# Decay branch reordered, its head outputs moved beside the next head, and the modulation product in 32-bit matmuls on four column groups

## The chip, the core and the metric

The kernel runs on one core of a Trainium2 chip. The metric is the device time of one execution in microseconds; lower is better. Inside the core five engines run side by side, each through a list of instructions of its own in order: TensorE (PE; PEld are its weight loads), VectorE (DVE), ScalarE (ACT), GpSimd (POOL), and SyncE (SP), which issues DMA transfers. They wait for one another with semaphores only.

## What is computed

Two transformer blocks, one after the other, on 512 tokens of width 1024. The change touches three places.

The decay branch (an mLSTM) of the first block:

```python
qk = silu(causal_conv(concat([ml_q, ml_k]), conv_w, conv_b)); mq, mk = split(qk)
w   = exp(d - m_t)                        # d from running sums of log-sigmoid(f) and from i
sc  = einsum('bhtd,bhsd->bhts', qc, kc) * w
h_c = (sc @ vc + ...) / max(abs(den), exp(-m_t))
hm  = rmsnorm(h_c, ml_norm_g)             # per head of 256
y_ml = merge_heads(hm) * sigmoid(ml_o)
... gates[:, :, 1] * (y_ml @ w_ml_proj)
```

The kernel does it for all 512 tokens at once, without the carried state.

The modulation vectors of the second block, for two conditions (c and c_ctx):

```python
mod   = silu(c)     @ w_mod + b_mod       # 1024 x 6144
mod_c = silu(c_ctx) @ w_mod + b_mod
```

They are needed only from the second block on, so their 24 groups of 256 columns are worked off between the heads of the first block.

## The kernel before

**The weight stream.** All weights come as 408 chunks of 128 x 1024 32-bit words (512 KB), in one fixed order (`stream_plan`). SP loads chunk c into `raw[c % 4]`. ScalarE rounds it to a high part (`split_high`, L214), GpSimd subtracts to a low part (`split_low`, L220). TensorE multiplies high by high, high by low and low by high in the fast reduced format (fp32r), three matmuls for one (`tile_unit` L240 to L242: 24 matmuls of 512 columns for a chunk; `rows_unit` L276 to L278: the same with tokens as the stationary side). The load of chunk c waits until the low part of chunk c - 4 is made (`load_chunks`); the high part waits until TensorE has used chunk c - 4. ScalarE splits some three chunks ahead of TensorE. The signal `used` is raised by the last matmul of a chunk.

**Banks.** PSUM has eight banks of 128 x 512. `emptied(b)` waits for whoever reads what was last put into bank b; `slot_bank` gives a chunk bank c % 4.

**The modulation.** Group j is two chunks. `mod_units` (L358) runs, for each of eight row blocks, one matmul with four stationary columns (high and low part of the two activations, `crhs`) and one with two, over 256 columns. `mod_copy` (L377) copies four rows to SBUF, `mod_turn` (L383) turns them with two small matmuls, `mod_add` (L388) adds high and low. Groups 0 to 7 stand in the stick-breaking heads between the sums and the y product, 8 to 11 in the decay heads, 12 to 15 in the out stage of the decay branch, 16 to 19 beside the cross queries, 20 to 23 in the cross-attention heads.

**The decay branch.** `ml_in_pe` (L603): the gate tiles i and f, then the values (eight chunks, all into banks 0 to 3, both halves), then sixteen tiles of queries and keys, then eight transposes of gate rows into banks 4 and 5. `ml_in_act` copies each query or key tile to a padded buffer (`pad`, two of them, L647; the copy of tile i waits for convolution i - 2), and `ml_in_dve` runs the four taps (L689, L692) and the silu product (L700). Before that VectorE makes the gate rows with two scans (L675 to L683). `ml_head_pe`, `ml_head_act` and `ml_head_dve` run once for each of four heads: running maximum (L707), scores (L713), weights, a gate tile into bank 0, sums (L723), a modulation group, a gate tile into bank 1. `ml_out_pe`, `ml_out_act` and `ml_out_dve` then go over the four heads once more: scale by the root of the mean square (L822), eight transposes (L797), gain and output gate (L829), high part (L809), low part (L834), with a modulation group beside each head. `ml_proj` follows in eight tiles.

SP's list stands in order too: all chunk loads, and between them the inputs of the next stages.

Of the kernel before, what the change touches and what calls it, by code (L numbers as in the profile page):

```python
# [4 lines left out]
F32 = mybir.dt.float32  # L5
# [37 lines left out]
        ("filt_b1", 1), ("filt_b2", 1), ("freq", 1)]  # L43
# [77 lines left out]
def program(nc, t):  # L121
# [63 lines left out]
    crhs = place("crhs", 206.5, [P, KT, 4], F32R)  # L185
# [3 lines left out]
    cact, csg = (small[:, i:i + 16].rearrange("p (k w) -> p k w", w=2) for i in (184, 200))  # L189
    gsc = small[:, 100:148]  # L190
# [3 lines left out]

    def load_chunks(q, upto):
# [13 lines left out]
    def split_high(q, n=1):  # L209
        for c in range(at_chunk["hi"], min(at_chunk["hi"] + n, TOTAL)):  # L210
            q.wait_ge(*raw_in[c % SLOTS].at(*NAMES[c]))
            if c >= SLOTS:
                q.wait_ge(*used.at(*NAMES[c - SLOTS]))
            q.e.activation(whi[c % SLOTS][:], raw[c % SLOTS][:], ACT.Copy).then_inc(*hi_made.up(*NAMES[c]))  # L214
            at_chunk["hi"] += 1

    def split_low(q):
        for c in range(TOTAL):
# [139 lines left out]
    def mod_units(q, j, b):  # L358
        e = q.e
        for c in range(2):  # L360
            wh, wl = begin("mod", j, c)
            q.wait_ge(*set_dve.at("c"))
            q.wait_ge(*lo_made.at("mod", j, c))
# [3 lines left out]
            for n in range(4):  # L367
                k, w = 4 * c + n, slice(n * 256, (n + 1) * 256)
                e.matmul(bank[b][0:4, 0:256], crhs[:, k, :], wh[:, w], start=(k == 0), stop=False, skip_group_check=True)
                i = e.matmul(bank[b][0:2, 0:256], crhs[:, k, 0:2], wl[:, w], start=False, stop=(k == KT - 1), skip_group_check=True)  # L370
            i.then_inc(*used.up("mod", j, c))

    def mod_copy(q, j, b):
# [3 lines left out]
        q.e.tensor_copy(mod_row_of(j)[0:4, :], bank[b][0:4, 0:256]).then_inc(*mod_dve.up("row", j))  # L377

    def mod_turn(q, j, b):
        q.wait_ge(*got["consts"].at("in"))  # L380
        q.wait_ge(*mod_dve.at("row", j))
        for i in range(2):
            ins = q.e.matmul(bank[b][:, 256 + 4 * i:260 + 4 * i], mod_row_of(j)[:, i * P:(i + 1) * P], ident[:, 0:4], start=True, stop=True)  # L383
        ins.then_inc(*mod_pe.up("turned", j))

    def mod_add(q, j, b):
        q.wait_ge(*mod_pe.at("turned", j))
        q.e.tensor_reduce(mod[:, 2 * j:2 * j + 2, :], bank[b][:, 256:264].rearrange("p (t s w) -> p t w s", t=2, s=2),  # L388
                          AX, ALU.add).then_inc(*mod_dve.up("added", j))
# [3 lines left out]
    def setup_act(q):  # L393
        q.wait_ge(*got["cols"].at("in"))
        q.e.activation(csg, cin, ACT.Sigmoid).then_inc(*set_act.up("sigmoid"))
        q.wait_ge(*set_dve.at("silu"))
        q.e.activation(crhs[:, :, 0:2], cact, ACT.Copy).then_inc(*set_act.up("hi"))

    def setup_dve(q):
        q.wait_ge(*set_act.at("sigmoid"))  # L400
        q.e.tensor_tensor(cact, csg, cin, ALU.mult).then_inc(*set_dve.up("silu"))
        q.wait_ge(*set_act.at("hi"))
        q.e.tensor_tensor(crhs[:, :, 2:4], cact, crhs[:, :, 0:2].bitcast(F32), ALU.subtract).then_inc(*set_dve.up("c"))
# [188 lines left out]
    hst = place("ml_hst", 152.25, [P, TT, ML_HD])  # L592
    rows = [place(f"ml_row{i}", 156.25 + 2 * i, [P, S]) for i in range(2)]
    ml_sig, ml_prod = [place(f"ml_sig{i}", 162.25 + 2 * i, [P, S]) for i in range(2)], place("ml_prod", 166.25, [P, S])
    mhi, mlo = place("ml_yhi", 104, [P, KT, S], F32R), place("ml_ylo", 136, [P, KT, S], F32R)
    acol = small[:, 0:16].rearrange("p (t h) -> p t h", t=TT)
    gcol = small[:, 16:32].rearrange("p (t h) -> p t h", t=TT)
# [3 lines left out]
    def ml_in_pe(q):  # L601
        for name in (("wi",), ("wf",)):
            tile_unit(q, name, slot_bank(*name), hhi, hlo)  # L603
        for half in range(2):
# [4 lines left out]
        for b, src, what in ((4, r_i, "i"), (5, r_t, "t")):  # L609
            q.wait_ge(*emptied(b))  # L610
            fill(b, "ml cols", what)
            q.wait_ge(*ml_dve.at("rows"))
            for tt in range(TT):
                i = q.e.transpose(bank[b][:, tt * P:(tt + 1) * P], src[:, tt * P:(tt + 1) * P], ident)
            i.then_inc(*ml_pe.up("cols", what))

    def ml_in_act(q):
# [15 lines left out]
        for half in range(2):  # L633
            split_high(q, 4)
            q.wait_ge(*used.at("mv", half, 3))
            for tt in range(TT):
                e.activation(mv[:, tt, 2 * half:2 * half + 2, 0:ML_HD], bank[tt][:].rearrange("p (h d) -> p h d", h=2),
                             ACT.Copy).then_inc(*ml_act.up("v", half, tt))
                take(ml_act, "mv", half, "rows", tt)
# [14 lines left out]
        q.wait_ge(*ml_pe.at("cols", "i"))  # L654
        e.activation(acol, bank[4][:].rearrange("p (t c) -> p t c", t=TT)[:, :, 0:ML_HEADS], ACT.Copy).then_inc(*ml_act.up("acol"))
        take(ml_act, "ml cols", "i")
        q.wait_ge(*ml_pe.at("cols", "t"))
# [1750 lines left out]
```

## Time and profile before

| | us |
|---|---|
| median of 3 runs | 2425.56 (2425.03 to 2426.66) |
| the profiled execution, its own time | 2425.49 |
| its span from first to last instruction | 2423.5 |
| TensorE busy | 2256.3 (93%) |
| ScalarE, VectorE, GpSimd busy | 895.1, 815.4, 991.3 |
| granted TensorE clock, mean | 0.967 of full speed |

The profile is of one execution. The granted clock is a share of 2.4 GHz; TensorE has two levels, 2.4 and 1.2 GHz, and a stretch between shows the mean. A row of the timeline has start, duration, engine, line of the kernel, operation, tile written and tiles read, and, in brackets, how long the engine stood idle before it and what ended that.

### The profile page before, as it was taken

To read this page: it belongs to the slowest core of one execution; us is meant where nothing else is said; L and a number is where in the kernel's file an instruction comes from. 1 tells how busy PE (TensorE), PEld (TensorE's weight loads), DVE (VectorE), ACT (ScalarE), POOL (GpSimd) and SP (SyncE) were. 2 spreads that over 40 slices of the span, in tenths; PEclk is the share of its full clock that TensorE was granted. 3 is DMA by queue.
4 is the path that set the end of the run, shared out by engine and by line. 5 is a ranking of instruction groups with operands and counts; after the bars stand their busy time and mean duration, and the time that the engine had idled before them with its cause. 6 is when DMAs were issued, how large, how long until landed. Compare 5 with 4: busy or idle time off the path is not lost.

```text
span 2423.5 us, 24419 instructions
## 1 busy us (share of the span) xinstructions
PE 2256.3 (93%) x10216; PEld 1813.6 (75%) x10216; DVE 815.4 (34%) x1108; ACT 895.1 (37%) x1288; POOL 991.3 (41%) x412
## 2 busy tenths in 40 slices
PE   6999999989789899999999988977699998999997
PEld 4877778777567777778888865865588886788886
DVE  3013322492430343533012036365632233633201
ACT  4236553344434444344224232333332223433321
POOL 3434444443445554344444422431334432444441
PEclk8999999999889899999999998998999999999999
DMA  4322233232324433323223221231223322323331
GB/s 148 101 87 87 93 99 96 88 95 79 96 78 148 124 120 96 130 86 114 96 96 96 96 79 65 74 136 35 68 90 96 96 78 70 105 96 96 105 96 44
DMA packets 61987, 228.75 MB, mean 94 GB/s; under 512 B 6996, under 2 KB 7380, under 8 KB 61366
## 3 DMA queue, kind: packets, MB, share of 16 engines
q1 hardware_dynamic: 61878, 227.19, 29.3%
q8 instruction: 81, 1.33, 0.2%
q14 instruction: 28, 0.23, 0.0%
HBM read 225.06 MB, written 2.10 MB: 94 GB/s over the span
## 4 chain that ended last, share of the span: by engine, by line
PE 85%; DVE 9%; ACT 4%; issue 1%; DMA 0%; POOL 0%; DVEq 0%; ACTq 0%
PE bank L240 15%; PE bank L241 15%; PE bank L242 15%; PE bank L1159 4%; PE bank L1161 4%; PE bank L1160 4%; DVE ml_acc L692 2%; PE bank L258 2%; PE bank L259 2%; PE bank L260 2%; PE bank L276 2%; PE bank L278 2%; PE bank L277 2%; PE bank L299 2%; PE bank L481 1%
## 5 line engine op out<-in xcount | busy, mean ns | idle before, releaser
L220 POOL TENSOR_TENSOR wlo<-raw,whi 128x1024 fp32r<-128x1024 f32 x408 | 991.1, 2437 | 1397.7 <-ACT whi L214 1397.5
L214 ACT ACTIVATE whi<-raw 128x1024 fp32r<-128x1024 f32 x408 | 426.0, 1054 | 513.1 <-PE bank L1161 205.4
L240 PE MATMUL bank<-hhi,whi 128*128 128x512 f32 x1440 | 569.7, 396 | 4.6 <-DVE gu L2035 2.0
L241 PE MATMUL bank<-hlo,whi 128*128 128x512 f32 x1440 | 564.0, 392 | 0.0
L242 PE MATMUL bank<-hhi,wlo 128*128 128x512 f32 x1440 | 563.8, 392 | 0.0
L240 PEld LDWEIGHTS bank<-hhi,whi 128*128 128x128 f32 x1440 | 272.7, 189 | 65.4 <-issue 7.9
L242 PEld LDWEIGHTS bank<-hhi,wlo 128*128 128x128 f32 x1440 | 272.4, 189 | 57.6
L241 PEld LDWEIGHTS bank<-hlo,whi 128*128 128x128 f32 x1440 | 272.6, 189 | 57.4 <-issue 1.5
L1159 PE MATMUL bank<-ff_uhi,whi 128*128 128x512 f32 x256 | 100.0, 391 | 0.0
L1160 PE MATMUL bank<-ff_ulo,whi 128*128 128x512 f32 x256 | 99.6, 389 | 0.0
L1161 PE MATMUL bank<-ff_uhi,wlo 128*128 128x512 f32 x256 | 99.6, 389 | 0.0
L258 PE MATMUL bank<-hhi,whi 128*128 128x512 f32 x128 | 53.4, 418 | 27.3 <-DVE hlo L335 13.1
L1159 PE MATMUL bank<-ffn_hi,whi 128*128 128x512 f32 x176 | 68.9, 391 | 0.0
L1160 PE MATMUL bank<-ffn_lo,whi 128*128 128x512 f32 x176 | 68.5, 389 | 0.0
L1161 PE MATMUL bank<-ffn_hi,wlo 128*128 128x512 f32 x176 | 68.5, 389 | 0.0
L1234 DVE TENSOR_TENSOR resid<-bank,resid 128x512 f32<-128x512 f32 x16 | 11.1, 692 | 162.4 <-PE bank L1161 162.4
L692 DVE SCALAR_TENSOR_TENSOR ml_acc<-ml_pad,cols,ml_acc 128x512 f32<-128x512 f32 x48 | 64.5, 1343 | 1.7
L1954 DVE SCALAR_TENSOR_TENSOR resid<-bank,mod,resid 128x512 f32<-128x512 f32 x16 | 12.0, 751 | 156.0 <-PE bank L1161 115.8
L276 PE MATMUL bank<-whi,hhi 128*128 128x512 f32 (+1 forms) x160 | 59.1, 369 | 3.1 <-ACT ml_i L625 1.5
L278 PE MATMUL bank<-wlo,hhi 128*128 128x512 f32 (+1 forms) x160 | 58.9, 368 | 0.0
L277 PE MATMUL bank<-whi,hlo 128*128 128x512 f32 (+1 forms) x160 | 58.9, 368 | 0.0
L1914 ACT ACTIVATE gate<-bank 128x512 f32<-128x512 f32 x32 | 19.1, 598 | 106.9 <-PE bank L242 106.9
(460 smaller groups left out, 3576.3 us busy)
## 6 DMA issues: line engine op xcount, KB each, us to landing
raw<-in_stream_dram SPq DMA_DIRECT2D x408, 512.0 KB, 3.5
x<-in_xT_dram SPq DMA_DIRECT2D x4, 512.0 KB, 5.2
resid<-in_xT_dram SPq DMA_DIRECT2D x1, 2048.0 KB, 7.7
out_dram<-result SPq DMA_DIRECT2D x4, 512.0 KB, 2.7
na_bias<-in_rpb_dram SPq DMA_DIRECT2D x1, 1792.0 KB, 7.4
x_mem<-in_memT_dram SPq DMA_DIRECT2D x1, 1024.0 KB, 4.9
ctx<-in_ctxT_dram SPq DMA_DIRECT2D x1, 1024.0 KB, 9.8
consts<-in_consts_dram SPq DMA_DIRECT2D x1, 704.0 KB, 10.8
```

What stands on the lines that cost most here:

```text
L214: q.e.activation(whi[c % SLOTS][:], raw[c % SLOTS][:], ACT.Copy).then_inc(*hi_made.up(*NAMES[c]))
L220: q.e.tensor_tensor(wlo[c % SLOTS][:], raw[c % SLOTS][:], whi[c % SLOTS][:].bitcast(F32), ALU.subtract).then_inc(*lo_made.up(*NAMES[c]))
L240: e.matmul(out, wh[:, w], hi[:, k, 0:cols], start=(k == 0), stop=False)
L241: e.matmul(out, wh[:, w], lo[:, k, 0:cols], start=False, stop=False)
L242: i = e.matmul(out, wl[:, w], hi[:, k, 0:cols], start=False, stop=(k == KT - 1))
L276: e.matmul(out, hi[:, k, tok], wh[:, w], start=(k == 0), stop=False)
L277: e.matmul(out, lo[:, k, tok], wh[:, w], start=False, stop=False)
L278: i = e.matmul(out, hi[:, k, tok], wl[:, w], start=False, stop=(k == KT - 1))
L692: e.scalar_tensor_tensor(acc[p][:], pad[p][:, tap:tap + S], col("conv_w", i + 16 * tap), acc[p][:], ALU.mult, ALU.add).then_inc(*ml_dve.up ...
L1159: e.matmul(bank[b][:], wh[:, w], hi[:, k, :], start=(k == 0), stop=False)
L1160: e.matmul(bank[b][:], wh[:, w], lo[:, k, :], start=False, stop=False)
L1161: i = e.matmul(bank[b][:], wl[:, w], hi[:, k, :], start=False, stop=(k == nk - 1))
```

## The change

**Modulation.** The chunks of the modulation are no longer split: ScalarE and GpSimd skip them (`is_split`), and the load of the chunk four places later waits until TensorE has used them. `mod_units` makes eight 32-bit matmuls for a group in place of sixteen fp32r ones: the stationary side is 32 columns (two activations and whatever stands beside them), and the four row blocks of a chunk go to four groups of 32 columns, that is to PSUM partitions 0, 32, 64 and 96. `mod_copy` copies all 128 rows, `mod_turn` multiplies with a selection matrix `mod_sel` (a new column block of the constants) that adds the four groups, `mod_add` becomes a copy.

**Order.** In `ml_in_pe` queries and keys come before the values. The gate columns become eight small 32-bit matmuls into bank 7, between keys and values. The second half of the values goes to banks 4 to 7. ScalarE copies the values last. A head waits for the values that it needs before its sums.

**Head outputs.** Head h's scaling, transposes, gain and split move into head h + 1 (`ml_normalise`, `ml_turn_pe`, `ml_rows`, `ml_high`, `ml_low`), with the root taken per head; only the last head's is left to the out stage, with groups 12 to 15 around it. All heads' rows have buffers of their own.

```diff
     def load_chunks(q, upto):
             if c >= SLOTS:
-                q.wait_ge(*lo_made.at(*NAMES[c - SLOTS]))
+                q.wait_ge(*(lo_made if is_split(c - SLOTS) else used).at(*NAMES[c - SLOTS]))
...
     def mod_units(q, j, b):
         for c in range(2):
-            wh, wl = begin("mod", j, c)
+            slot = CHUNK_OF["mod", j, c] % SLOTS
+            begin("mod", j, c)
             q.wait_ge(*set_dve.at("c"))
-            q.wait_ge(*lo_made.at("mod", j, c))
+            q.wait_ge(*raw_in[slot].at("mod", j, c))
...
             for n in range(4):
-                k, w = 4 * c + n, slice(n * 256, (n + 1) * 256)
-                e.matmul(bank[b][0:4, 0:256], crhs[:, k, :], wh[:, w], start=(k == 0), stop=False, skip_group_check=True)
-                i = e.matmul(bank[b][0:2, 0:256], crhs[:, k, 0:2], wl[:, w], start=False, stop=(k == KT - 1), skip_group_check=True)
+                at = CACT_AT + 2 * (4 * c + n)
+                i = e.matmul(bank[b][32 * n:32 * n + 32, 0:256], small[:, at:at + 32], raw[slot][:, n * 256:(n + 1) * 256], start=(c == 0), stop=(c == 1),
+                             skip_group_check=True)
             i.then_inc(*used.up("mod", j, c))
...
     def ml_in_pe(q):
         for name in (("wi",), ("wf",)):
             tile_unit(q, name, slot_bank(*name), hhi, hlo)
+        for name in CONV:
+            tile_unit(q, name, slot_bank(*name), hhi, hlo)
+        q.wait_ge(*emptied(7))
+        fill(7, "ml cols")
...
+                i = q.e.matmul(bank[7][:, at:at + ML_HEADS], src[:, tt * P:(tt + 1) * P], ident[:, 0:ML_HEADS], start=True, stop=True)
+        i.then_inc(*ml_pe.up("cols"))
         for half in range(2):
             for n in range(4):
-                rows_unit(q, ("mv", half, n), 0, TT, hhi, hlo, 2 * n, 512)
-        for name in CONV:
-            tile_unit(q, name, slot_bank(*name), hhi, hlo)
...
+                rows_unit(q, ("mv", half, n), 4 * half, TT, hhi, hlo, 2 * n, 512)
...
     def ml_head_pe(q, h):
         tile_unit(q, ("gate1", 2 * h), 0, hhi, hlo)
+        q.wait_ge(*ml_act.at("v", h // 2, TT - 1))
...
         mod_units(q, 8 + h, 2)
+        if h:
+            ml_turn_pe(q, h - 1)
         tile_unit(q, ("gate1", 2 * h + 1), 1, hhi, hlo)
         mod_turn(q, 8 + h, 2)
...
     def ml_head_act(q, h):
...
-        split_high(q, 3)
+        ms = ssq.rearrange("p (t h) -> p t h", t=TT)[:, :, h]
+        q.wait_ge(*ml_act.at("square", h, TT - 1))
+        e.activation(ms, ms, ACT.Sqrt, bias=epsc, scale=1.0 / ML_HD).then_inc(*ml_act.up("root", h))
+        split_high(q, 2)
+        if h:
+            ml_high(q, h - 1)
+        split_high(q)
...
     def ml_head_dve(q, h):
             take(ml_dve, "ml scores", h, c)
+        if h:
+            ml_normalise(q, h - 1)
         for i in range(TT):
...
         mod_copy(q, 8 + h, 2)
+        if h:
+            ml_rows(q, h - 1)
+            ml_low(q, h - 1)
         mod_add(q, 8 + h, 2)
...
     def ml_out_pe(q):
-        for h in range(ML_HEADS):
-            j = 12 + h
-            mod_units(q, j, h % 2)
...
+        mod_units(q, 12, 2)
+        mod_units(q, 13, 1)
+        ml_turn_pe(q, ML_HEADS - 1)
+        mod_turn(q, 12, 2)
+        mod_units(q, 14, 2)
+        mod_turn(q, 13, 1)
+        mod_units(q, 15, 1)
+        mod_turn(q, 14, 2)
+        mod_turn(q, 15, 1)
...
     def ml_out_act(q):
+        split_high(q, 4)
+        ml_high(q, ML_HEADS - 1)
+        split_high(q, 4)
...
     def ml_out_dve(q):
+        ml_normalise(q, ML_HEADS - 1)
+        mod_copy(q, 12, 2)
+        ml_rows(q, ML_HEADS - 1)
+        mod_add(q, 12, 2)
+        mod_copy(q, 13, 1)
+        ml_low(q, ML_HEADS - 1)
...
     def stream_plan():
-    for half in range(2):
-        rows(("mv", half), "w_in", mv + half * 512, 512)
     for i in range(8):
         tile(("mq", i), "w_in", mq + i * P)
     for i in range(8):
         tile(("mk", i), "w_in", mk + i * P)
+    for half in range(2):
+        rows(("mv", half), "w_in", mv + half * 512, 512)
```

## Rows read from the trace of the kernel before

**Rows 1.** The page: the chain that ended last, by engine.

```profile
PE 85%; DVE 9%; ACT 4%; issue 1%; DMA 0%; POOL 0%; DVEq 0%; ACTq 0%
```

**Rows 2.** Stages: us, busy (times) of PE PEld DVE ACT POOL, clock, DMA share, GB/s.

```profile
451.00:539.00 88.00, 88.00 (x392) 72.71 (x391) 76.47 (x72) 38.53 (x55) 41.96 (x16) 1.00 0.29 90
539.00:554.40 15.40, 7.48 (x20) 4.04 (x19) 9.18 (x17) 6.62 (x14) 1.69 (x2) 0.67 0.11 34
554.40:640.00 85.60, 85.60 (x408) 67.20 (x406) 17.31 (x65) 42.15 (x107) 33.45 (x15) 1.00 0.27 81
640.00:684.40 44.40, 20.19 (x116) 15.92 (x115) 31.91 (x42) 15.48 (x20) 22.23 (x10) 0.70 0.41 129
684.40:731.00 46.60, 46.60 (x198) 38.44 (x199) 10.65 (x17) 14.89 (x18) 20.13 (x8) 0.96 0.20 58
```

**Rows 3.** Waits of TensorE: total us, times, longest.

```profile
PE bank L797 <- DVE ml_hst L822: 22.6, 4, 8.4
```

**Rows 4.** Timeline of the out stage: two scalings on VectorE, GpSimd's splits.

```profile
642.55 7.92 DVE L822 TENSOR_SCALAR ml_hst<-ml_hm,small 128x256 f32<-128x256 f32 x4
...
659.23 1.13 DVE L822 TENSOR_SCALAR ml_hst<-ml_hm,small 128x256 f32<-128x256 f32 x4
...
636.19 14.13 POOL L220 TENSOR_TENSOR wlo<-raw,whi 128x1024 fp32r<-128x1024 f32 x6 [10.93 <-ACT whi L214]
```

**Rows 5.** Timeline, first stick-breaking head: first load of a group, first behind it.

```profile
182.65 0.09 PEld L369 LDWEIGHTS bank<-whi,crhs 128*4 128x4 f32 x1
...
184.51 0.30 PEld L490 LDWEIGHTS bank<-sb_att,sb_kv 128*128 128x128 f32 x2
```

**Rows 6.** Timeline, decay head 3: ten 32-bit products, and the next load.

```profile
627.92 4.31 PEld L723 LDWEIGHTS bank<-ml_v,ml_p 128*128 128x128 f32 x20
...
632.26 0.09 PEld L369 LDWEIGHTS bank<-whi,crhs 128*4 128x4 f32 x1
```

**Rows 7.** Timeline, neighbourhood attention: from 64 columns back to 128.

```profile
1614.88 1.28 PEld L1762 LDWEIGHTS bank<-na_pt,na_nvst 128*64 128x64 f32 x12 [1.04 <-ACT na_pt L1804]
1616.33 0.19 PEld L1616 LDWEIGHTS bank<-hy_zh,whi 128*128 128x128 f32 x1 [0.17 <-issue]
```

**Rows 8.** Timeline, cross queries, head 1: TensorE's wait for ScalarE's square.

```profile
760.77 0.73 PEld L299 LDWEIGHTS bank<-mem_sq,ones 128*128 128x128 f32 x4 [1.83 <-ACT mem_sq L291]
```

**Rows 9.** Page: the two split groups, and the chunk loads (median us to landing).

```profile
L220 POOL TENSOR_TENSOR wlo<-raw,whi 128x1024 fp32r<-128x1024 f32 x408 | 991.1, 2437 | 1397.7 <-ACT whi L214 1397.5
L214 ACT ACTIVATE whi<-raw 128x1024 fp32r<-128x1024 f32 x408 | 426.0, 1054 | 513.1 <-PE bank L1161 205.4
...
raw<-in_stream_dram SPq DMA_DIRECT2D x408, 512.0 KB, 3.5
```

**Rows 10.** Timeline, first stick-breaking head: the wait for VectorE's masking.

```profile
177.42 0.30 PEld L479 LDWEIGHTS bank<-consts 128*128 128x128 f32 x2 [2.36 <-DVE sb_sp L535]
```

**Rows 11.** Timeline: gate rows, a pair of convolutions, ScalarE's copy of a tile.

```profile
402.79 0.69 ACT L623 ACTIVATE ml_f<-bank,cols 128x512 f32<-128x512 f32 x1 [4.38 <-PE bank L242]
...
416.57 0.69 DVE L683 TENSOR_TENSOR ml_t<-ml_t,ml_f 128x512 f32<-128x512 f32 x1
...
529.61 0.69 DVE L700 TENSOR_TENSOR ml_qk<-ml_acc,ml_csig 128x512 f32<-128x512 f32 x1
...
538.18 0.60 ACT L647 ACTIVATE ml_pad<-bank 128x512 f32<-128x512 f32 x1 [1.23 <-PE bank L242]
...
540.86 0.68 DVE L700 TENSOR_TENSOR ml_qk<-ml_acc,ml_csig 128x512 f32<-128x512 f32 x1
```

**Rows 12.** Timeline: first load of decay head 3, and of its gate tile.

```profile
617.39 0.30 PEld L707 LDWEIGHTS bank<-ml_f,consts 128*128 128x128 f32 x2
...
622.57 0.19 PEld L240 LDWEIGHTS bank<-hhi,whi 128*128 128x128 f32 x1
```

**Rows 13.** Timeline: eight transposes of gate rows behind the last key tile.

```profile
537.75 0.59 PEld L614 LDWEIGHTS bank<-consts,ml_i 128*128 128x128 f32 x4
538.31 0.47 PEld L614 LDWEIGHTS bank<-consts,ml_t 128*128 128x128 f32 x4
```

More of the change, by code:

```diff
@@ L387, in mod_add @@
         q.wait_ge(*mod_pe.at("turned", j))
-        q.e.tensor_reduce(mod[:, 2 * j:2 * j + 2, :], bank[b][:, 256:264].rearrange("p (t s w) -> p t w s", t=2, s=2),
-                          AX, ALU.add).then_inc(*mod_dve.up("added", j))
+        q.e.tensor_copy(mod[:, 2 * j:2 * j + 2, :], bank[b][:, 256:260].rearrange("p (t w) -> p t w", t=2)).then_inc(*mod_dve.up("added", j))
         take(mod_dve, "mod sums", j)
@@ L632, in ml_in_act @@
         e.activation(r_t[:], r_t[:], ACT.Ln, bias=1.0).then_inc(*ml_act.up("ln"))
-        for half in range(2):
[L634 to L639, printed above, removed]
         for i in range(2 * KT):
@@ L653, in ml_in_act @@
         conv_sigmoid(q, 2 * KT - 1)
[L654 to L657, printed above, removed]
-        e.activation(gcol, bank[5][:].rearrange("p (t c) -> p t c", t=TT)[:, :, 0:ML_HEADS], ACT.Exp, scale=-1.0).then_inc(*ml_act.up("gcol"))
-        take(ml_act, "ml cols", "t")
+        q.wait_ge(*ml_pe.at("cols"))
+        e.activation(small[:, 0:16], bank[7][:, 0:16], ACT.Copy).then_inc(*ml_act.up("acol"))
+        e.activation(small[:, 16:32], bank[7][:, 16:32], ACT.Exp, scale=-1.0).then_inc(*ml_act.up("gcol"))
+        take(ml_act, "ml cols")
+        for half in range(2):
+            split_high(q, 4)
+            q.wait_ge(*used.at("mv", half, 3))
+            for tt in range(TT):
+                e.activation(mv[:, tt, 2 * half:2 * half + 2, 0:ML_HD], bank[4 * half + tt][:].rearrange("p (h d) -> p h d", h=2),
+                             ACT.Copy).then_inc(*ml_act.up("v", half, tt))
+                take(ml_act, "mv", half, "rows", tt)
     def conv_sigmoid(q, i):
@@ L725, in ml_head_pe, with ml_turn_bank, ml_turn_pe @@
         mod_units(q, 8 + h, 2)
+        if h:
+            ml_turn_pe(q, h - 1)
         tile_unit(q, ("gate1", 2 * h + 1), 1, hhi, hlo)
         mod_turn(q, 8 + h, 2)
+    def ml_turn_bank(c):
+        return 3 * c
+    def ml_turn_pe(q, h):
+        for c in range(2):
+            b = ml_turn_bank(c)
+            q.wait_ge(*ml_dve.at("normed", h, TT - 1))
+            q.wait_ge(*emptied(b))
+            fill(b, "ml turned", h, c)
+            for i in range(TT):
+                ins = q.e.transpose(bank[b][:, i * P:(i + 1) * P], hst[:, i, c * P:(c + 1) * P], ident)
+            ins.then_inc(*ml_pe.up("turned", h, c))
     def ml_head_act(q, h):
@@ new lines, in ml_normalise @@
+    def ml_normalise(q, h):
+        ms = ssq.rearrange("p (t h) -> p t h", t=TT)[:, :, h]
+        q.wait_ge(*ml_act.at("root", h))
+        q.e.reciprocal(ms, ms).then_inc(*ml_dve.up("rms", h))
+        q.wait_ge(*ml_dve.at("rms", h))
+        q.wait_ge(*ml_act.at("hm", h, TT - 1))
+        if h:
+            q.wait_ge(*ml_pe.at("turned", h - 1, 1))
+        for i in range(TT):
+            q.e.tensor_scalar(hst[:, i, :], hm[:, h, i, :], small[:, 32 + 4 * i + h:33 + 4 * i + h], None, ALU.mult).then_inc(*ml_dve.up("normed", h, i))
@@ new lines, in ml_rows, with ml_high @@
+    def ml_rows(q, h):
+        for c in range(2):
+            u, b = 2 * h + c, ml_turn_bank(c)
+            q.wait_ge(*ml_pe.at("turned", h, c))
+            q.wait_ge(*ml_act.at("square", h, TT - 1))
+            q.e.scalar_tensor_tensor(rows[:, u, :], bank[b][:], col("ml_norm_g", u), ml_o[:, u, :], ALU.mult, ALU.mult).then_inc(*ml_dve.up("row", h, c))
+            take(ml_dve, "ml turned", h, c)
+    def ml_high(q, h):
+        for c in range(2):
+            q.wait_ge(*ml_dve.at("row", h, c))
+            q.e.activation(mhi[:, 2 * h + c, :], rows[:, 2 * h + c, :], ACT.Copy).then_inc(*ml_act.up("yhi", h, c))
@@ new lines, in ml_low @@
+    def ml_low(q, h):
+        for c in range(2):
+            u = 2 * h + c
+            q.wait_ge(*ml_act.at("yhi", h, c))
+            q.e.tensor_tensor(mlo[:, u, :], rows[:, u, :], mhi[:, u, :].bitcast(F32), ALU.subtract).then_inc(*ml_dve.up("ylo", h, c))
+    def ml_out_pe(q):
+        mod_units(q, 12, 2)
[7 more added lines that the diff above has]
+        mod_turn(q, 15, 1)
@@ L945, in x_in_dve @@
                 norm_mem.invert(q)
-            q.wait_ge(*x_dve.at("mod row"))
             mod_copy(q, 16 + h, 4)
@@ L2238, in stream_plan @@
         tile(("mk", i), "w_in", mk + i * P)
+    for half in range(2):
+        rows(("mv", half), "w_in", mv + half * 512, 512)
     for h in range(ML_HEADS):
```

104 lines of the change are left out of this document (31 added, 73 removed).

## The prediction

> **What bounds the kernel now.** I read the page first [rows 1]: TensorE holds 85% of the chain that ended last, so time can come only from stretches where TensorE waits or works slower than it might. The table by stage comes next [rows 2]. In the decay branch two stretches stand out: 539 to 554.4 us, with TensorE busy for 7.5 of 15.4 us at a granted clock of 0.67, and 640 to 684.4 us, with 20.2 of 44.4 us at 0.70. The stages beside them (88.0 us of queries and keys, 85.6 us of decay heads) are full, so whatever is added to TensorE there is added to the end. The list of waits names the larger gap [rows 3]: the out stage waits 22.6 us in four pieces for the scaled head. The timeline shows why the latter is so long [rows 4]: four scalings took 7.92 us while GpSimd ran its splits for 14.1 us without a pause, and 1.13 us when GpSimd was idle. The modulation work is small but on the path: 16 matmuls per group of 256 columns take 1.86 us between the sums and the y product of a head [rows 5].
>
> **A modulation group in 32-bit.** Call its TensorE time m; now it is 1.86 us [rows 5]. The change makes eight 32-bit matmuls of 256 columns, and a 32-bit matmul is two records: ten products of 257 columns show as 20 records in 4.34 us, 0.217 us each [rows 6]. No row of before has neighbours in different column groups, so I bound it. If nothing overlaps, m is 16 records, 3.47 us. If the four groups run fully side by side, it is 4 records, 0.87 us. I take a value between: the two records of one matmul use the same 32 columns and follow each other, but the second record of one matmul can run beside the first record of the next. Then 9 record lengths of 16 remain, 1.95 us. To this comes the change of array shape: after the 64-column products of the neighbourhood attention the next weight load stood still for 0.17 us [rows 7]; twice per group, on the way in and out, is 0.34 us (bounds: nothing, and that). So m = 2.3 us, 0.44 us more than now; bounds 0.87 and 3.8.
>
> A rule of the Trainium skill, "TensorEngine Tiling (Array Packing)", Key Properties, speaks against this change: changing the tiling mode drains TensorE, while different tiles may load and multiply in parallel. The 0.17 us agrees with the drain; no run here shows the parallel part yet. By its "up to 4x" the sum would end at the second rival's time below.
>
> Where m lies on the path: in 8 stick-breaking, 4 decay and 4 cross-attention heads the group stands in TensorE's own order between matmuls that don't wait for long, so 16 x 0.44 = +7.0 us. In the projection of the cross queries there are four more groups. Groups 0 and 3 add 0.9 us. At 1 and 2 TensorE waits 1.83 us for a square [rows 8] that ScalarE starts only after two weight splits in its list, 1.05 us each [rows 9]; one of them is of a modulation chunk and falls away, so the square comes about 1 us earlier and still covers the longer group: -1.9 us. Sum here: +6.0 us.
>
> The chunks of the modulation lose their split: 48 of 408, each 1.05 us of ScalarE and 2.44 us of GpSimd [rows 9]. These engines are beside the path, so this is worth nothing by itself except where GpSimd stood in VectorE's way. In the first stick-breaking head TensorE waited 2.36 us for the masking on VectorE [rows 10], beside which GpSimd ran two splits of 2.4 us; one split less can give up to 2.4, and I take -1.0 us, once, as this is the only head with such a wait. Raw buffers of these chunks now come free when TensorE has used them and not after the split, and all 408 loads stand in one SP queue behind such waits. In the heads that gives each load over 8 us ahead of its split against 3.5 us for a load [rows 9], so nothing there.
>
> **Queries and keys first.** The gate rows are computed by VectorE after the forget tile [rows 11]: ScalarE reads it at 402.8 us and VectorE ends its five steps at 417.3. Now this lies under the values. Afterwards the convolutions start in its wake: TensorE starts the sixteen tiles at 402.6, needs 87.0 us for sixteen (88.0 less 1.0 for the transposes that the stretch from 451 us also holds [rows 2, 13]), 5.44 us each, and ends at 489.6; VectorE starts at 417 and takes 11.25 us for two tiles [rows 11], 5.63 each. Tiles keep four banks, and the bank of tile 15 is emptied only after convolution 13 (417 + 14 x 5.63 - 0.7 = 495.1), a sigmoid, a split and the copy on ScalarE (about 0.6, 1.05 and 0.60 [rows 9, 11]): 497.6 with the steps between. The second token block of the values needs that bank. After the columns (16 records instead of 8 transposes, 1.8 us) TensorE arrives there at 492.8 and waits 4.8 us. So the values end at 497.6 + 42.2 = 539.8. I also charge 1.9 us for a clock at half after this wait: the stretch after the out stage had a granted clock of 0.96 over 46.6 us [rows 2], that is 3.7 us at 1.2 GHz. The head then needs from its first matmul to its gate tile 5.2 us, as head 3 (617.39 to 622.57 [rows 12]), since convolutions and columns are long done. The gate tile starts at 546.9 instead of 554.4 [rows 2]: -7.5 us (bounds: -14 if VectorE catches up and nothing waits, -5 if the values also wait for the split of their fourth chunk, which ScalarE has queued behind the last sigmoid and one table load and which I find 0.4 us early). The new wait of a head for its values costs nothing: the copies end 2 us into head 0 and are needed after 10.
>
> **Head outputs beside the next head.** Heads 1 to 3 get eight transposes each on a full TensorE. Eight took 1.03 us at full clock [rows 13]: +3.1 us. Their scaling, gain and split on VectorE and ScalarE fit into the 22.7 us of a head, where these are busy for 17.3 and 42.2 of 85.6 us [rows 2]. The root adds two table loads per head to ScalarE; the second ends about when the next head's first exponent can start. I take nothing (bounds 0 and +3).
>
> The out stage keeps one head and four modulation groups. I count from the end of the last gate tile, the beginning of the 44.4 us [rows 2]. Groups 12 and 13 run from 0.75 to 5.35 (their four chunks were loaded behind head 3); the last head is scaled by 2.1, since GpSimd has nothing to split; transposes to 6.4, turn to 6.85, the first half of group 14 to 8.0. That frees the buffer of the first ml_proj chunk: its load lands at 11.5, its split on ScalarE ends at 12.6 and on GpSimd at 15.0 [rows 9]. Before, the loads for this stage ran far ahead; now this chain is late, and TensorE (done at 12.8) and the last gain and split (9.5) are not. ml_proj starts at 15.1 and not at 44.4: -29.3 us (bounds: -24 if several loads share the queue for 2 us each or more, -31 if the slots come sooner).
>
> **The sum.** +6.0 - 1.0 - 7.5 + 3.1 - 29.3 = -28.7 us. The profiled execution took 2425.49 us (span 2423.5 and 2.0 around it), 0.07 us from the median of 2425.56. So 2396.8, rounded to **2397 us**.
>
> **The rivals.** First: column groups don't overlap, the change doesn't do what it says, m = 3.47 to 3.8. Then the 16 heads pay 16 x 1.95 = 31.2, the cross queries 4.1, the out stage gives 25.5, and -1.0, -7.5, +3.1 stay: +4.4, 2430; without the shape changes 2422; middle 2427. For it: every pair of 32-bit records in the trace follows at full length [rows 6]. Against it: these all use one group, so none could have overlapped. Second: all four groups run side by side, m = 0.87 + 0.34 = 1.2: the heads give 10.6, the cross queries 3.2, the out stage 30.0, the same rest, -49.2, 2376. Against it: a matmul's two records lie next to each other in the queue. The Trainium skill ("TensorE: Matmul & The Clock Gate", The mechanism) says that matmuls start and end strictly in program order; by that the forecast's overlap of two is all that is left, and no run here shows it yet. Third, on the other side: each change of column group costs what the change of shape costs, 0.17 us, seven times more per group. Then m = 3.8 + 1.2 = 5.0, the heads pay 50, the cross queries 9, the out stage gives 21, +32.4: 2458. About 22 us of time hang on each us of m, so the change is slower from m = 3.6 us on, whatever the decay branch gives. Fourth: the branch does not close up, because VectorE paces the convolutions or the ml_proj chunk comes later than I count; both bounds together leave +8: 2404, inside the forecast.
>
> **How the numbers follow.** Forecast (overlap of two, 2386 to 2406) 0.46; full overlap (2370 to 2386) 0.19; no overlap (2418 to 2432) 0.23; a price per group (over 2432) 0.12. The range from 2374 to 2430 leaves out about 0.05 below and 0.15 above. A measurement of this kernel can tell some 0.2%, 5 us, from no change. Faster by more: 0.46 + 0.19 and a fifth of the third case, 0.70; within: 0.15; slower: 0.15.
>
> **What would show it.** m is read between the last sums and the first y product of a stick-breaking head: 2.3 us by the forecast, 3.5 or more by the first rival, 1.2 by the second, 5 by the third. The distance from the last gate tile to ml_proj should be 15 us, with GpSimd's split of the first ml_proj chunk as the last releaser. The idle time before head 0 (in the 15.4 us from 539 us on [rows 2]) should be gone, and one of 4 to 5 us stand at the second token block of the values, released by a copy of ScalarE. Scalings of the head should take 1.1 us for four, as without GpSimd beside them [rows 4]. If m is under 2.6 us and the time still above 2410, the decay branch is where I am wrong.

## The result, and the profile after

The changed kernel takes 2374.07 us (2372.74 to 2374.44, 4 runs) against 2426.11 us of the kernel before on the same chip: the ratio is 0.9784 (0.9772 to 0.9795), 52 us less. The forecast was 2397 us with a range from 2374 to 2430; the time lies at its lower edge (2373.2 us if the ratio is applied to the 2425.56 us that the forecast started from), 2 us from the second rival's 2376 us. The direction was right, the size was not.

The two profiled executions, stage by stage. A stage begins with the first weight load of its first matmul, and the decay heads end with the last weight load of the turn behind the last gate tile.

| stage | before, us | after, us | difference | the sum said |
|---|---|---|---|---|
| up to the first stick-breaking head | 162.0 | 162.2 | +0.2 | 0 |
| stick-breaking heads | 185.9 | 180.6 | -5.3 | +2.5 |
| their projection | 43.5 | 45.0 | +1.6 | 0 |
| gate tiles, values, queries, keys, to head 0's gate tile | 162.9 | 150.8 | -12.2 | -7.5 |
| decay heads from there on | 85.9 | 85.8 | -0.1 | +4.9 |
| out stage | 44.2 | 14.0 | -30.2 | -29.3 |
| projection behind it | 45.1 | 46.0 | +0.9 | 0 |
| cross queries and memory | 132.1 | 129.8 | -2.3 | -1.0 |
| cross-attention heads | 89.5 | 86.7 | -2.7 | +1.8 |
| all the rest | 1472.4 | 1471.6 | -0.8 | 0 |

The table by stage of the changed kernel answers to [rows 2] (us, busy time and count of PE, PEld, DVE, ACT, POOL, then clock, DMA share, GB/s): the stick-breaking heads, their projection, the sixteen tiles of queries and keys, the values, head 0, the out stage, the projection behind it.

```profile
162.19:342.80 180.61, 177.48 (x898) 134.02 (x896) 31.40 (x88) 101.67 (x143) 39.09 (x17) 1.00 0.25 92
342.80:387.85 45.05, 45.05 (x192) 37.09 (x193) 4.86 (x8) 13.92 (x17) 20.34 (x9) 0.96 0.32 104
398.70:485.76 87.06, 87.06 (x385) 72.07 (x384) 77.96 (x72) 40.24 (x58) 39.18 (x15) 1.00 0.29 90
...
487.66:533.18 45.52, 43.75 (x194) 35.89 (x194) 11.41 (x13) 13.36 (x19) 17.62 (x8) 1.00 0.32 93
533.18:555.53 22.35, 22.35 (x108) 16.69 (x107) 4.68 (x17) 12.69 (x33) 4.09 (x2) 1.00 0.19 71
...
624.40:638.36 13.96, 9.91 (x89) 6.32 (x88) 5.97 (x18) 3.75 (x6) 2.46 (x2) 0.71 0.82 298
638.36:684.00 45.64, 45.61 (x190) 37.56 (x191) 9.69 (x14) 14.65 (x17) 22.10 (x9) 0.94 0.31 94
```

Of the two idle stretches of [rows 2] the first is gone, and head 0 runs at full clock; the out stage is down to 14 us, with GpSimd busy for 2.5 of them and TensorE for 9.9. The price shows in the second row: the projection behind the stick-breaking heads runs at a mean clock of 0.96, where a window over its 43.5 us of before shows 1.00.

The timeline of the first stick-breaking head gives m (start, duration, engine, line, operation):

```profile
181.30 0.59 PEld L376 LDWEIGHTS bank<-raw,small 128*32 128x32 f32 x16
182.30 0.30 PEld L494 LDWEIGHTS bank<-sb_att,sb_kv 128*128 128x128 f32 x2 [0.41 <-issue]
```

From the group's first load to the y product 1.00 us pass, where [rows 5] had 1.86. Before the first load 0.17 us are lost: in the second head, which has no wait for the masking, it takes 18.52 us from the head's first load to the group's, instead of 18.35. So m is 1.17 us by the forecast's measure, and the second to seventh head shrink from 22.8 to 22.12 us. The forecast had m at 2.3.

The values' new wait and its releaser stand in the timeline at the second token block (last row), behind the copy of ScalarE and two of the convolutions of VectorE that lead to it, the first of them in an idle stretch of GpSimd:

```profile
416.98 2.33 DVE L694 SCALAR_TENSOR_TENSOR ml_acc<-ml_pad,cols,ml_acc 128x512 f32<-128x512 f32 x3
...
418.70 5.67 POOL L225 TENSOR_TENSOR wlo<-raw,whi 128x1024 fp32r<-128x1024 f32 x2 [6.84 <-ACT whi L220]
...
484.66 4.30 DVE L694 SCALAR_TENSOR_TENSOR ml_acc<-ml_pad,cols,ml_acc 128x512 f32<-128x512 f32 x3
...
490.48 0.58 ACT L644 ACTIVATE ml_pad<-bank 128x512 f32<-128x512 f32 x1
...
491.11 0.19 PEld L281 LDWEIGHTS bank<-whi,hhi 128*128 128x128 f32 x1 [2.20 <-ACT ml_pad L644]
```

It stands where it was forecast and has the releaser that was forecast, with 2.2 us instead of 4.8: at the start VectorE ran three taps in 2.33 us, while GpSimd stood idle for 6.84 us, and not in the 4.3 us of the steady state beside splits, so it caught up some 2.5 us. After a wait of 2.2 us the clock stayed at 1.00.

The end of the out stage is the chain that was forecast, load, high part, low part, first tile:

```profile
634.76 1.06 ACT L220 ACTIVATE whi<-raw 128x1024 fp32r<-128x1024 f32 x1 [5.33 <-DMA raw<-in_stream_dram]
...
635.89 4.68 POOL L225 TENSOR_TENSOR wlo<-raw,whi 128x1024 fp32r<-128x1024 f32 x2 [26.66 <-ACT whi L220]
...
638.39 0.76 PE L245 MATMUL bank<-ml_yhi,whi 128*128 128x512 f32 x1 [1.22 <-POOL wlo L225]
```

### The profile page after: what moved, and what is told of

Same layout as the page of the kernel before. It is cut to its first block, busy times and chain, and to the rows that moved or that the text cites. A ratio compares the mean times of both kernels' runs of the same rounds, so it can differ in the third digit from the quotient of the medians.

```text
span 2372.5 us, 24298 instructions
## 1 busy us (share of the span) xinstructions
PE 2233.7 (94%) x10224; PEld 1789.4 (75%) x10224; DVE 775.1 (33%) x1108; ACT 855.2 (36%) x1248; POOL 877.7 (37%) x364
## 4 chain that ended last, share of the span: by engine, by line
PE 85%; DVE 9%; ACT 4%; issue 1%; DMA 1%; POOL 0%; DVEq 0%; ACTq 0%
PE bank L245 15%; PE bank L246 15%; PE bank L247 15%; PE bank L1198 4%; PE bank L1197 4%; PE bank L1196 4%; DVE ml_acc L694 2%; PE bank L263 2%; PE bank L264 2%; PE bank L265 2%; PE bank L281 2%; PE bank L283 2%; PE bank L282 2%; PE bank L304 2%; PE bank L485 1%
## 5 line engine op out<-in xcount | busy, mean ns | idle before, releaser
L225 POOL TENSOR_TENSOR wlo<-raw,whi 128x1024 fp32r<-128x1024 f32 x360 | 877.5, 2443 | 1460.3 <-ACT whi L220 1460.2
L220 ACT ACTIVATE whi<-raw 128x1024 fp32r<-128x1024 f32 x360 | 378.1, 1054 | 482.5 <-PE bank L1198 205.4
L534 DVE SCALAR_TENSOR_TENSOR sb_sp<-bank,sb_tmp 128x512 f32<-128x512 f32 (+3 forms) x32 | 13.5, 483 | 172.6 <-ACT sb_tmp L509 172.6
```

Of the source, the lines that this page charges most:

```text
L225: q.e.tensor_tensor(wlo[c % SLOTS][:], raw[c % SLOTS][:], whi[c % SLOTS][:].bitcast(F32), ALU.subtract).then_inc(*lo_made.up(*NAMES[c]))
```

## The experiments

Times are medians beside the kernel before on the same chip (2425.9 to 2426.3 us).

**Which part gives what.** The change was divided into its modulation hunks and its decay branch hunks; each was put on the kernel before alone.

> The modulation part of the change alone, on the kernel before: order of the decay branch and its head outputs as before. Theory (the four column groups run side by side, so a group costs 1.16 us net and not 1.86): 16 heads x -0.70 = -11.2 us, cross queries -3.2, first masking wait -1.7, of which some 3.4 come back at the end of the stick-breaking stage, where TensorE then waits longer for the last head's low part and starts the projection at half clock. In the out stage GpSimd loses eight splits, so the scalings of 7.9 us get shorter; by rows of the changed kernel 5 to 15 us. Together about 2402 us (2395 to 2410). Rival (the modulation gives little, the time came from the branch): 2420 or more.

Measured: 2394.58 us, ratio 0.9871 (0.9856 to 0.9886), -31.4 us.

> The decay branch part of the change alone: queries and keys first, head outputs beside the next head, with the modulation as before (16 fp32r matmuls a group, chunks split). Theory: head 0 starts about 10 us earlier and its cold start is gone (-12 us together), +2.5 us for transposes in heads 1 to 3, the out stage falls from 44.3 to about 20 us, since it still waits for splits of modulation chunks on GpSimd: about 2394 us (2388 to 2402). With the theory of the first run the two parts together should make about the -52 us of the whole change. Rival (the branch closes up only because the modulation chunks are no longer split): 2405 or more.

Measured: 2401.69 us, ratio 0.9897 (0.9883 to 0.9912), -24.3 us. The branch gives less and the modulation more than expected (its time lies below its range). Together they give -55.7, nearly the -52.0 of the whole; the four runs of the branch alone spread from 2396.2 to 2404.0 us. The out stage shows why the two don't just add. It took 44.2 us before, 30.1 with the modulation alone, 24.4 with the branch alone, 14.0 with both: the two gains there make 33.9 us, the whole change 30.2, so 3.7 us are counted twice. In the run with the branch alone VectorE's four scalings of the last head took 9.28 us beside seven splits without a pause, as the timeline of that run shows:

```profile
627.62 17.42 POOL L220 TENSOR_TENSOR wlo<-raw,whi 128x1024 fp32r<-128x1024 f32 x7 [11.24 <-ACT whi L214]
...
633.54 9.28 DVE L822 TENSOR_SCALAR ml_hst<-ml_hm,small 128x256 f32<-128x256 f32 x4
```

In the timeline of the modulation alone GpSimd is idle beside the first four scalings of the out stage, and they take 1.14 us:

```profile
632.90 1.14 DVE L826 TENSOR_SCALAR ml_hst<-ml_hm,small 128x256 f32<-128x256 f32 x4
```

The Trainium skill ("SBUF — State Buffer", Who interferes with whom) says that GpSimd shares a pair of ports with VectorE, which scalings like these (`tensor_scalar`) can use too, and that whoever issues first holds the pair for its whole instruction. The rows agree with it: 2.32 us for one scaling are about one split (2.49 us).

**What sets m.** Two kernels put the eight matmuls into G = 1 or 2 groups of 32 columns; they copy only the 32 or 64 rows that are then in use and clear the rest once. A third keeps four groups and changes the order in which the matmuls are listed, with the waits for both chunks ahead of all eight.

```diff
-  e.matmul(bank[b][32 * n:32 * n + 32, 0:256], ..., start=(c == 0), stop=(c == 1))
+  e.matmul(bank[b][32 * (n % G):32 * (n % G) + 32, 0:256], ..., start=(c == 0 and n < G), stop=(c == 1 and n >= 4 - G))
```

> The changed kernel with all eight 32-bit matmuls of a group in one group of 32 columns (partitions 0 to 31, accumulated over all eight), all else the same. Theory (only different column groups run side by side): 16 records of 0.217 us, 3.47 us instead of 1.00 between the last sums and the y product, 2.5 us more for each of 24 groups, some 3 us back at the end of the stick-breaking stage: about 2424 us (2416 to 2430). Rival (a stationary side of 32 columns is fast by itself, wherever it goes): 1.0 us and 2374 us.

Measured: 2424.34 us, ratio 0.9991 (0.9981 to 1.0001). The gain of the whole change is gone.

> The changed kernel with the eight 32-bit matmuls of a group on two groups of 32 columns in turn (0, 1, 0, 1), accumulated. Theory (each column group works its own list): 8 record lengths, 1.74 us, plus about 0.1, between one column group (3.57) and four (1.00); some 0.8 us more than the changed kernel for each of 24 groups, about 2391 us. Rival (the gain comes only when all four groups are in use): 3 us or more, 2415 us.

Measured: 2386.9 us (one run), 4 us less than expected and far from the rival's 2415.

```diff
-  for c in range(2):
-      for n in range(4):
+  for n in range(4):
+      for c in range(2):
```

> The changed kernel with the eight matmuls of a group in another order: the two that go to the same column group stand next to each other (four records of one group in a row). Theory A (each column group works through its own matmuls whatever stands between them in the list): still 1.0 us, 2374 us. Theory B (matmuls start strictly in the order of the list, so only neighbours in different groups can overlap): 13 of 16 record lengths, 2.82 us, 1.8 us more per group, about 2410 us.

Measured: 2375.15 us, ratio 0.979 (0.9775 to 0.9804), the changed kernel's time.

The timeline of the kernel with one column group, at the same place; its last row is a narrow stretch of it that holds the first two matmuls:

```profile
181.62 3.16 PEld L376 LDWEIGHTS bank<-raw,small 128*32 128x32 f32 x16
185.19 0.30 PEld L494 LDWEIGHTS bank<-sb_att,sb_kv 128*128 128x128 f32 x2 [0.41 <-issue]
...
181.62 0.62 PE L376 MATMUL bank<-raw,small 128*32 128x256 f32 x2
```

The same with two column groups:

```profile
180.47 1.44 PEld L376 LDWEIGHTS bank<-raw,small 128*32 128x32 f32 x16
182.32 0.30 PEld L494 LDWEIGHTS bank<-sb_att,sb_kv 128*128 128x128 f32 x2 [0.41 <-issue]
```

And with four, neighbours in one group; the last row is again a narrow stretch, with the first four matmuls:

```profile
181.77 0.61 PEld L376 LDWEIGHTS bank<-raw,small 128*32 128x32 f32 x16
182.79 0.30 PEld L495 LDWEIGHTS bank<-sb_att,sb_kv 128*128 128x128 f32 x2 [0.41 <-issue]
...
181.77 0.44 PE L376 MATMUL bank<-raw,small 128*32 128x256 f32 x4
```

One group needs 3.57 us, two 1.85, four 1.00, and 1.02 in the other order. With one group a record starts every 0.216 us; with four the records of all groups start together, even where the list has the same group twice in a row and so four records of it in a row. There the first four starts lie 0.04 us apart, and 0.02 us in the changed kernel. Theory A holds as far as these kernels go: a column group takes its own next record though up to four records of another group stand together ahead of it. The forecast's assumption, that the second record of a matmul holds up the next matmul, would have needed 2.8 us in the last kernel. So the Trainium skill's rule of matmuls that start and end strictly in program order ("TensorE: Matmul & The Clock Gate", The mechanism) isn't what these rows show for column groups, while the independent tiles and the factor of up to four of "TensorEngine Tiling (Array Packing)" (Key Properties; Overview) fit: 3.57 / 1.00 = 3.6.

**TensorE's time or the relief of GpSimd.** Here the modulation chunks are split again, though nobody reads the parts.

```diff
     def is_split(c):
-        return NAMES[c][0] != "mod"
+        return True
...
+                q.wait_ge(*lo_made.at(*NAMES[c - SLOTS]))
+                if NAMES[c - SLOTS][0] == "mod":
+                    q.wait_ge(*used.at(*NAMES[c - SLOTS]))
```

> The changed kernel with the modulation chunks still split on ScalarE and GpSimd (nobody reads the parts), 32-bit matmuls as changed; a raw buffer comes free when both its low part is made and TensorE has used it. It parts the modulation's gain into TensorE's time and the relief of GpSimd. Theory (in the out stage GpSimd's splits without a pause slow the last head's scalings, 9.3 us in the run with the branch part alone, and stand ahead of the projection's first chunk): heads unchanged at m = 1.0, the out stage 22 to 25 us instead of 14.0, the first masking wait back at 2 us, about 2385 us (2381 to 2390). Rival (all of the gain is TensorE's shorter group): 2376 us or less.

Measured: 2402.88 us, ratio 0.9902 (0.9889 to 0.9916): 27.6 us more than the changed kernel on the same chip (2375.26 us, below), not 11. The out stage grew to 22 us as expected; beyond that the stick-breaking heads took 188.2 us (180.6 in the changed kernel) and the cross queries and memory 141.9 (129.8). The timeline of the third stick-breaking head shows the first of them:

```profile
218.64 4.80 POOL L227 TENSOR_TENSOR wlo<-raw,whi 128x1024 fp32r<-128x1024 f32 x2 [4.24 <-ACT whi L222]
...
219.32 4.68 DVE L541 TENSOR_TENSOR sb_sp<-sb_sp,consts 128x128 f32<-128x128 f32 x4
...
224.05 0.30 PEld L485 LDWEIGHTS bank<-consts 128*128 128x128 f32 x2 [0.92 <-DVE sb_sp L541]
```

The same place in the timeline of the changed kernel:

```profile
215.42 0.89 DVE L539 TENSOR_TENSOR sb_sp<-sb_sp,consts 128x128 f32<-128x128 f32 x4
...
216.60 2.39 POOL L225 TENSOR_TENSOR wlo<-raw,whi 128x1024 fp32r<-128x1024 f32 x1 [9.43 <-ACT whi L220]
```

Four maskings take 4.68 us beside two splits and 0.89 without, and TensorE then waits 0.92 us in that head. The shorter group pays only if the cover it takes away isn't needed.

In the cross queries it is ScalarE's split that is in the way, not GpSimd's. The timeline of head 1 there has the split of a modulation chunk, which waits for its load, just ahead of the square; the first row is the group that uses the chunk four places before it:

```profile
725.60 0.59 PEld L378 LDWEIGHTS bank<-raw,small 128*32 128x32 f32 x16 [0.35 <-issue]
...
729.76 1.06 ACT L222 ACTIVATE whi<-raw 128x1024 fp32r<-128x1024 f32 x1 [2.02 <-DMA raw<-in_stream_dram]
...
731.17 1.35 PEld L306 LDWEIGHTS bank<-mem_sq,ones 128*128 128x128 f32 x4 [4.99 <-ACT mem_sq L298]
```

In the changed kernel TensorE waits less for the same square:

```profile
712.65 0.73 PEld L304 LDWEIGHTS bank<-mem_sq,ones 128*128 128x128 f32 x4 [1.90 <-ACT mem_sq L296]
```

The wait is 3.1 us longer: 1.06 for the split and 2.02 for its chunk, whose load may start here only when TensorE has used the chunk four places before. Behind this wait TensorE needs 15.3 us at a clock of 0.59 for what takes 9.6 at 1.00 in the changed kernel. So of the 27.6 us 12.1 lie in this stage, and two thirds of the longer wait shown come from the later reload that this run brings with it (a raw buffer waits for its low part and for TensorE); 7.5 lie in the stick-breaking heads and 8 in the out stage, where this run doesn't part the reload from the splits' work. As a price of the splits alone 27.6 us is too high.

**The order.** Values ahead of queries and keys again, all else as changed.

```diff
+        for half in range(2):
+            for n in range(4):
+                rows_unit(q, ("mv", half, n), 0, TT, hhi, hlo, 2 * n, 512)
         for name in CONV:
             tile_unit(q, name, slot_bank(*name), hhi, hlo)
...
-        for half in range(2):
-            for n in range(4):
-                rows_unit(q, ("mv", half, n), 4 * half, TT, hhi, hlo, 2 * n, 512)
```

> The changed kernel with the values projected ahead of queries and keys again (both halves in banks 0 to 3, as before), all else as changed. It prices the order by itself. Theory (the gate rows and the wake of the convolutions stand open again before head 0, and the wait lets the clock fall): by the run with the modulation part alone, whose stretch from the gate tiles to head 0 took 152.6 us against 145.4 in the changed kernel and whose head 0 took 24.2 against 22.35, about +9 us, 2383 us. The step of the prediction said 7.5. Rival (the order is worth little, GpSimd's lighter load closed that gap): under 2377 us.

Measured: 2381.26 us, ratio 0.9818 (0.9803 to 0.9833), 7 us above the changed kernel. The way from the gate tiles to head 0 takes 152.6 us (145.4), with the wait back at its old place, and head 0 at half clock 24.5 instead of 22.35:

```profile
541.02 0.50 PEld L709 LDWEIGHTS bank<-ml_f,consts 128*128 128x128 f32 x2 [4.33 <-ACT small L660]
```

Both stretches together are 9.4 us; 1.7 of them come back in the projection behind the out stage and in the cross queries (45.0 and 129.2 us instead of 46.0 and 129.8). The prediction's 7.5 for this step is near the 7 us.

Other banks for the values:

```diff
+    V_BANKS = [[4, 5, 6, 0], [2, 3, 1, 7]]
...
-                rows_unit(q, ("mv", half, n), 4 * half, TT, hhi, hlo, 2 * n, 512)
+                rows_unit(q, ("mv", half, n), V_BANKS[half], TT, hhi, hlo, 2 * n, 512)
```

> The changed kernel with other banks for the values: the first half in banks 4, 5, 6, 0 and the second in 2, 3, 1, 7, so that no token block needs the bank of key tile 15 before the second half. Theory (the 2.2 us wait at the second token block is for that bank alone): the wait goes, TensorE runs through from the columns to head 0, 2.2 us less: about 2372 us, the same within noise, but the stretch from the columns to head 0 shrinks from 45.5 to 43.3 us. Rival (a next wait takes its place, for the split of the values' chunks behind ScalarE's sigmoids, or at head 0 for the last queries and keys): the stretch stays at 45 us or the wait shows up at another line.

Measured: 2374.45 us, ratio 0.9787 (0.9772 to 0.9801), no change. The rival was right: the wait left the second token block and stood at head 0, whose first product needs bank 3, now one of the second half's.

```profile
533.38 0.30 PEld L712 LDWEIGHTS bank<-ml_f,consts 128*128 128x128 f32 x2 [1.60 <-ACT ml_v L662]
```

**The out stage.** The projection starts ahead of the last head's part (`part(u, ks)` is tile u's matmuls of the row blocks ks), with the modulation groups between its tiles.

```diff
+MOD_BEHIND = {2: 12, 4: 13, 6: 14, 7: 15}
...
-        ml_out_pe(q)
-        gated_pe(q, "ml_proj", mhi, mlo, ml_dve.at("ylo", ML_HEADS - 1, 1))
+        ml_proj_pe(q)
...
+        part(0, range(6))
+        ml_turn_pe(q, ML_HEADS - 1)
+        part(1, range(6))
+        part(0, range(6, KT))
+        part(1, range(6, KT))
+        for u in range(2, KT):
+            part(u, range(KT))
...
+            if u in MOD_BEHIND:
+                mod_units(q, MOD_BEHIND[u], mod_bank(MOD_BEHIND[u]))
```

> The changed kernel with the out stage dissolved: the projection behind the decay branch starts with the six row blocks of its first two tiles that do not need the last head, the last head's transposes stand between them, and the four modulation groups 12 to 15 go behind tiles 2, 4, 6 and 7. Theory (the 14.0 us between the last gate tile and the projection are the chain of load, high part and low part of its first chunk, held up by the modulation chunks ahead of it in the stream): 14 us go, 0.8 for the transposes and 4 x 1.4 us for the groups come back on the path, and 3 us at half clock go too: about -9 us, 2365 us (2362 to 2370). Rival (the stage is bound by the last head's own chain of scaling, transposes, gain, high and low, or the stream can not feed the projection faster): 2372 or more, with the wait at row block 6 of the first tile or on low parts.

Measured: 2371.39 us, ratio 0.9776 (0.9759 to 0.9792), some 3 us less than the changed kernel and not 9, near the rival's 2372. The part from the last gate tile to the end of the projection shrank from 60.0 to 51.5 us, as expected, but the first query tiles then waited 3.1 us for a low part, because the load of one of them stood behind a modulation chunk that TensorE had not used yet, and the tile behind the wait took 7.0 us instead of 5.4 at a clock of 0.76. With the group that stands there that is nearly 6 of the 8.5 us.

Both edits together, and the first tile of the projection behind the stick-breaking heads waits for the low part row block by row block:

```diff
         for k in range(KT):
             w = slice(k * P, (k + 1) * P)
+            if ready:
+                q.wait_ge(*ready(k))
...
-        gated_pe(q, "sb_proj", sb_yhi, sb_ylo, sb_dve.at("ylo", SB_HEADS - 1))
+        gated_pe(q, "sb_proj", sb_yhi, sb_ylo, lambda k: sb_dve.at("ylo", k))
```

> Both of the former, and the first tile of the projection behind the stick-breaking heads waits for the low part row block by row block and not for the last head before it starts. Theory (the 2.98 us wait and the 3.4 us at half clock behind it came back because the modulation group no longer covers the last head's tail): -4.5 us there, -2.2 for the value banks, -9 for the early projection: about 2358 us. Rival (the wait reappears at the next tile, whose chunk is late, or inside the first tile): nothing from this part, 2363 us.

Measured: 2368.11 us, ratio 0.9761 (0.9747 to 0.9776), above both the 2358 and the rival's 2363. The stick-breaking part did what was expected: from its first head to the end of its projection 221.0 us instead of 225.6, with no wait for the last head. That is 4.6 of the 6.0 us. The value banks gave nothing (above), and the early projection still paid 3.1 us at the first query tiles.

The last version mends the value banks and the place of the modulation groups:

```diff
-    V_BANKS = [[4, 5, 6, 0], [2, 3, 1, 7]]
+    V_BANKS = [[4, 5, 6, 3], [7, 0, 2, 1]]
...
-MOD_BEHIND = {2: 12, 4: 13, 6: 14, 7: 15}
+MOD_BEHIND = {1: 13, 3: 14, 5: 15}
...
+        mod_units(q, 12, mod_bank(12))
         part(0, range(6))
+        mod_turn(q, 12, mod_bank(12))
         ml_turn_pe(q, ML_HEADS - 1)
```

> The version with all three earlier edits, mended where its trace showed new waits: group 12 goes to the head of the out stage and 13, 14, 15 behind tiles 1, 3 and 5 of the projection (so that the first query tile's load no longer waits for a modulation chunk: 3.1 us), and the values' first half uses banks 4, 5, 6, 3 and the second 7, 0, 2, 1 (so that head 0's first product no longer waits for the last copies: 1.2 us). Theory (these waits cost their length): about 2364 us, against 2368 with the three edits and 2374 as changed. Rival (the next link, the last head's chain of scaling, transposes and parts, takes their place): 2368.

> The changed kernel once more beside the former, for the comparison on one chip: 2374 us (2372 to 2376) by every theory.

Measured: 2362.51 us, ratio 0.9737 (0.9724 to 0.975), and 2375.26 us for the changed kernel beside it, ratio 0.9789 (0.9775 to 0.9802). The last version is 12.7 us below the changed kernel, as its theory said (2364). Its table by stage (stick-breaking heads, their projection, the way to head 0, the decay heads, the projection with the groups):

```profile
162.60:340.20 177.60, 177.37 (x899) 133.99 (x897) 30.69 (x86) 99.38 (x140) 37.79 (x16) 1.00 0.24 86
340.20:383.60 43.40, 43.40 (x194) 35.93 (x194) 5.60 (x9) 16.12 (x19) 21.66 (x10) 1.00 0.43 135
383.60:526.90 143.30, 143.30 (x642) 118.90 (x641) 92.48 (x90) 55.95 (x79) 63.49 (x24) 1.00 0.29 92
526.90:617.80 90.90, 90.90 (x450) 69.28 (x448) 39.43 (x98) 52.72 (x128) 16.78 (x7) 1.00 0.26 87
617.80:674.00 56.20, 52.81 (x283) 41.26 (x283) 21.12 (x32) 17.90 (x22) 25.15 (x10) 0.97 0.43 150
```

TensorE is busy from the first stick-breaking head to the last gate tile but for 0.2 us.

## Why the prediction was wrong, and where it was right

**The step that failed is m.** It took the two records of one matmul for a barrier in the queue and added two changes of shape: 2.3 us. The runs with one, two and four column groups show 3.57, 1.85 and 1.00 us, and the run with neighbours in one group shows that the order doesn't matter: the second rival's case, for which the prediction had 1.2 us, 2376 us and a chance of 0.19. The argument that was set against it, that a matmul's two records lie next to each other, fell. With 0.17 added to each m, 2.02 us goes with 2386.9 us and 3.74 with 2424.3, 22 us per us of m, as the prediction said (between 1.17 and 2.02, by the one run, only 15). At its 2.3 this line gives 2393 us. So the other terms together were 4 us off, the miss of 23 us is mostly m, and the first rival was priced well too (2427 against 2424). That the second rival's 2376 is so near is partly luck, for its other terms had errors of 1 to 5 us both ways, as the next paragraphs show.

**The other terms**, by the table above. The out stage was right in size, chain and releaser (14.0 against 15.1 us by the sum, about 14.4 with the second rival's m). The way to head 0 was 4.7 us better than the sum: 2.6 of it is the shorter wait, since VectorE caught up, and 1.9 the half clock that didn't come. Eight transposes cost 0.82 us per head (in head 1 from their first load at 571.71 us to the gate tile's at 572.53), where 1.03 was taken. In the cross queries the groups with a square behind them became 1.3 us shorter each, where 1 was taken; 1.4 us came back further on, where TensorE waits for the memory (7.3 us instead of 5.9).

**What was left out.** The group covered something in the last stick-breaking head. With it shorter, TensorE waits 2.98 us for the last low part and starts the projection at half clock: 1.8 and 1.6 us given back.

```profile
342.80 0.19 PEld L245 LDWEIGHTS bank<-sb_yhi,whi 128*128 128x128 f32 x1 [2.98 <-DVE sb_ylo L543]
```

The rows of before had 1.16 us there. The run with three edits let the first tile begin without the last head, and both went, which shows the cause. In the first head the masking's wait went as said, with 1.7 us where 1.0 was taken.

**The splits, "worth nothing by itself".** That holds no longer once the group is short: with the splits back the changed kernel loses 7.5 us in the stick-breaking heads, beside VectorE's maskings, and 27.6 in all, part of it by the later reload (see above). In the total this did little harm, since the sum for the out stage already counted on an idle GpSimd; as a reason it was wrong.

## What to carry to other kernels

When small matmuls are packed into column groups, measure the packed group and the same work in one column group: the ratio is the price, and here the order in which they were listed made no difference. When work on an engine beside the path is taken away, look for what it slows on the path, not only for what waits for it. And a step that gets shorter takes its cover along: look at the end of its loop for the wait that it hid.

## What the runs showed that was not expected

- Records of different column groups start together although the list has them one after the other: four starts within 0.04 us where each group stood twice in a row.
- VectorE's operations beside splits on GpSimd took several times as long: four scalings 9.28 us against 1.14, four maskings 4.68 against 0.89.
- A wait of 2.2 us left the granted clock at 1.00 in the stretch behind it, one of 2.98 us was followed by a projection at 0.96 and one of 4.33 us (values first) by a head at 0.90. What else decides it isn't shown.
